# Gate and merge products of a two-layer decoder trunk: from full-height products to two streams on the upper and lower 64 rows

## Time and profile before

| What | Value |
|---|---|
| Time, median of 3 runs (lowest to highest) | 772.97 us (772.43 to 774.43) |
| Profiled execution, its time as the span on the core | 770.6 us |
| TensorE products busy | 750.7 us (97% of the span), 6302 instructions |
| TensorE weight loads busy | 703.4 us (91%) |
| VectorE busy | 566.9 us (74%) |
| ScalarE busy | 404.7 us (53%) |
| GpSimd busy | 130.8 us (17%) |
| Share of TensorE in the chain that ended last | 84%, of VectorE 11% |

### The profile page before, as it was taken

How to read it: one execution, slowest core, us unless ns; L and a number is a source line. 1 busy time by engine, 2 the same in 40 slices (tenths; PEclk the granted TensorE clock), 3 DMA queues, 4 the chain that set the end, 5 groups by cost and what they waited for, 6 DMA issues and landing times.

```text
span 770.6 us, 16973 instructions
## 1 busy us (share of the span) xinstructions
PE 750.7 (97%) x6302; PEld 703.4 (91%) x6302; DVE 566.9 (74%) x1015; ACT 404.7 (53%) x805; POOL 130.8 (17%) x222
## 2 busy tenths in 40 slices
PE   8999999999999999999999989999999999999994
PEld 7997898988889999999869989988988999999993
DVE  4475689998779575665774687999977876766676
ACT  5544277666556444444445455865655563444452
POOL 2331014331100033100600000444011000000033
PEclk9999999999999999999999999999999999999998
DMA  8988456666845688765528774666667455656531
GB/s 315 295 286 263 127 165 182 204 220 220 293 161 169 187 249 276 239 175 181 167 87 249 236 228 146 196 191 208 220 231 282 129 176 185 181 176 189 174 129 56
DMA packets 42938, 154.94 MB, mean 201 GB/s; under 512 B 6640, under 2 KB 7664, under 8 KB 42096
## 3 DMA queue, kind: packets, MB, share of 16 engines
q1 hardware_dynamic: 33952, 115.55, 47.9%
q0 software_dynamic: 8912, 38.37, 14.9%
HBM read 145.77 MB, written 13.34 MB: 206 GB/s over the span
## 4 chain that ended last, share of the span: by engine, by line
PE 84%; DVE 11%; issue 2%; DMA 2%; ACT 1%; SPq 0%; DVEq 0%
PE bank L732 22%; PE bank L733 22%; PE bank L734 22%; PE bank L750 4%; DVE w_lo L1305 2%; PE bank L960 2%; DMA ring<-weights_dram 2%; DVE probs L1520 2%; PE bank L743 1%; PE bank L1001 1%; PE bank L901 1%; DVE probs_t L1535 1%; PE bank L895 1%; PE bank L931 1%; DVE u_max L1495 1%
## 5 line engine op out<-in xcount | busy, mean ns | idle before, releaser
L732 PE MATMUL bank<-x_hi,w_hi 128*128 128x264 f32 x1208 | 350.1, 290 | 1.4 <-DVE w_lo L1305 1.4
L1305 DVE TENSOR_TENSOR w_lo<-ring,w_hi 128x1024 fp32r<-128x1024 f32 x202 | 247.9, 1228 | 136.1 <-ACT w_hi L1103 132.4
L734 PE MATMUL bank<-x_lo,w_hi 128*128 128x264 f32 x1208 | 342.7, 284 | 0.0
L733 PE MATMUL bank<-x_hi,w_lo 128*128 128x264 f32 x1208 | 342.4, 283 | 0.0
L1103 ACT ACTIVATE w_hi<-ring 128x1024 fp32r<-128x1024 f32 x202 | 213.9, 1060 | 54.8 <-DMA ring<-weights_dram 27.1
L732 PEld LDWEIGHTS bank<-x_hi,w_hi 128*128 128x128 f32 x1208 | 227.6, 188 | 5.6 <-issue 3.3
L733 PEld LDWEIGHTS bank<-x_hi,w_lo 128*128 128x128 f32 x1208 | 227.8, 189 | 0.4
L734 PEld LDWEIGHTS bank<-x_lo,w_hi 128*128 128x128 f32 x1208 | 226.8, 188 | 0.0
L732 PE MATMUL bank<-h_rounded,w_hi 128*128 128x264 f32 x352 | 100.3, 285 | 0.2
L733 PE MATMUL bank<-h_rounded,w_lo 128*128 128x264 f32 x352 | 100.2, 285 | 0.0
L1155 ACT ACTIVATE h<-bank 128x264 f32<-128x264 f32 x88 | 35.1, 398 | 75.6 <-PE bank L734 70.0
(11 more groups left out here) (273 smaller groups left out, 1052.4 us busy)
## 6 DMA issues: line engine op xcount, KB each, us to landing
ring<-weights_dram SPq DMA_DIRECT2D x208, 512.0 KB, 4.0
cache_a<-kcmp_dram POOLq DMA_DIRECT2D x32, 128.0 KB, 4.1
cache_b<-vcmp_dram POOLq DMA_DIRECT2D x32, 128.0 KB, 3.9
cache_a<-ksel_dram POOLq DMA_DIRECT2D x32, 128.0 KB, 3.3
cache_b<-vsel_dram POOLq DMA_DIRECT2D x32, 128.0 KB, 3.2
kwin_out_dram<-kwin_dram POOLq DMA_DIRECT2D x8, 512.0 KB, 4.1
vwin_out_dram<-vwin_dram POOLq DMA_DIRECT2D x8, 512.0 KB, 6.0
cache_a<-kwin_dram POOLq DMA_DIRECT2D x2, 2048.0 KB, 11.4
```

The lines of the kernel that those rows point to most:

```text
L732: pe.matmul(out, w_high[:, k0 + k, :], high, start=(k == 0), stop=False)
L733: pe.matmul(out, w_rest[:, k0 + k, :], high, start=False, stop=False)
L734: ins = pe.matmul(out, w_high[:, k0 + k, :], rest, start=False, stop=(k == kn - 1))
L1305: dve.tensor_tensor(w_lo[:, slot % RING], ring[:, slot % RING], w_hi[:, d % HI_RING].bitcast(F32), ALU.subtract).then_inc(w_lo_ready, 1)
```

```diff
--- before.py
+++ after.py
@@ -182,7 +182,29 @@
 SLOTS_OF_STEP = {"dense": 1, "cmp_k": 1, "cmp_v": 1, "gate": 1, "merge": 2, "out": 1, "pre_k": 1, "pre_v": 1}
 COMPRESS = ("cmp_k", "cmp_v", "pre_k", "pre_v")
 SLOT_OF, SLOTS, SPLIT_SLOTS = {}, 0, []
-for _l, _step, _i in STEPS:
+
+
+
+
+LAST_GATE = ("gate", 3 * KT8 - 1)
+RUN = [(s, i, j) for s, i in ORDERS[0] if s in ("gate", "merge") and (s, i) != LAST_GATE
+       for j in range(1 + (s == "merge"))] + [(*LAST_GATE, 0)]
+LAG = 4
+
+
+def slot_steps():
+
+    order = []
+    for l in range(DEPTH):
+        steps = [(l, step, i) for step, i in ORDERS[l]]
+        steps.remove((l, *LAST_GATE))
+        steps.insert(steps.index((l, "merge", KT8 - 1)) + 1, (l, *LAST_GATE))
+        order += steps
+    return order
+
+
+SLOT_STEPS = slot_steps()
+for _l, _step, _i in SLOT_STEPS:
     if _step in SLOTS_OF_STEP and not (_step in ("pre_k", "pre_v") and _i):
         SLOT_OF[_l, _step, _i] = SLOTS
         if _step not in COMPRESS:
@@ -193,6 +215,8 @@
 SPLITS = len(SPLIT_SLOTS)
 HI_RING = 3
 D0, D1, SA, SB, PT0, PT1, OT, MI = range(8)
+RUN_BANKS = (D1, D0, SA, SB, PT0, PT1, OT)
+RUN_FILLS = [(step, i, k) for step, i, j in RUN[:-1] for k in ((0,) if step == "gate" else ((0, 1), (2,))[j])]
 
 
 def banks_of(l, step, i):
@@ -204,9 +228,9 @@
     if step == "dense":
         return [(FIRST_TILES.index(i) if i < len(FIRST_TILES) else i) % 2]
     if step == "gate":
-        return [(KEPT + i) % 2]
+        return [MI] if (step, i) == LAST_GATE else [RUN_BANKS[RUN_FILLS.index((step, i, 0)) % len(RUN_BANKS)]]
     if step == "merge":
-        return [SA, SB, PT0] if i % 2 == 0 else [PT1, OT, MI]
+        return [RUN_BANKS[RUN_FILLS.index((step, i, j)) % len(RUN_BANKS)] for j in range(3)]
     if step == "out":
         return [(KEPT + 3 * KT8 + i) % 2]
     if step in ("turn", "cmp_pv"):
@@ -271,6 +295,9 @@
             for step, i in COMPRESS_STEPS[l].get(n, []):
                 if step in ("cmp_k", "cmp_v"):
                     split[l, step, i] = split.pop((l, "dense", FIRST_TILES[n + 1]))
+        first = SPLIT_NO[SLOT_OF[l, *LAST_GATE]]
+        split[l, *LAST_GATE] = [first, first + 1, first + 2]
+        split[l, "merge", KT8 - 1] = []
         split[l, "norm", 0] = split[l, "out", KT8 - 1]
         split[l, "out", KT8 - 1], split[l, "out", KT8 - 2] = split[l, "out", KT8 - 2], []
     return split
@@ -422,6 +449,7 @@
         output_ready, last_ready, centered = sem("output_ready"), sem("last_ready"), sem("centered")
         scaled, residual = sem("scaled"), sem("residual")
         filled = [sem(f"bank{b}_filled") for b in range(8)]
+        upper_done = sem("upper_rows_done")
         emptied = [sem(f"bank{b}_emptied") for b in range(8)]
         tables_ready = sem("tables_ready")
         ones_ready = sem("ones_ready")
@@ -465,6 +493,8 @@
         def wait_slot(eng, l, step, i, j=None):
 
             s = SLOT_OF[l, step, i] + (SLOTS_OF_STEP[step] - 1 if j is None else j)
+            if step in ("gate", "merge") and (step, i) != LAST_GATE:
+                s += 1
             eng.wait_ge(slots_done, RING + s + 1)
 
         def wait_filled(eng, l, step, i, j=0):
@@ -752,6 +782,53 @@
 
                 def x_tile(k):
                     return x_hi[:, k, :], x_lo[:, k, :]
+
+                def gates_and_merges():
+
+                    each = KT8 * 3
+                    first_slot = SLOT_OF[l, "gate", 0]
+                    banks, weights_of = {}, {}
+
+                    def part_of_product(lower, n):
+
+                        s, k, part = n // each, n % each // 3, n % 3
+                        step, i, j = RUN[s - 1 if lower else s]
+                        rows = slice(HD, P) if lower else slice(0, HD)
+                        last_gate = (step, i) == LAST_GATE
+                        if step == "gate":
+                            b, k0, kn, high, rest = 0, 0, KT8, x_hi[rows, k, :], x_lo[rows, k, :]
+                        elif j == 1:
+                            b, k0, kn, high, rest = 2, 0, KT8, h_r[rows, Y_C_HI + k, :], h_r[rows, Q + k, :]
+                        elif k < 4:
+                            b, k0, kn, high, rest = 0, 0, 4, h_r[rows, Y_A_HI + k, :], h_r[rows, PU + k, :]
+                        else:
+                            b, k0, kn, high, rest = 1, 4, 4, h_r[rows, Y_B_HI + k - 4, :], h_r[rows, CB + k - 4, :]
+                        begins, ends = k == k0 and part == 0, k == k0 + kn - 1 and part == 2
+                        if not lower and k == 0 and part == 0:
+                            weights_of[s % 2] = split_weight_at(first_slot + s)
+                            if (step, i, j) == ("merge", 0, 0):
+                                pe.wait_ge(y_split, len(Y_PARTS) * l + 2)
+                            if (step, i, j) == ("merge", 0, 1):
+                                pe.wait_ge(y_split, len(Y_PARTS) * (l + 1))
+                        opens = begins and lower == last_gate
+                        if opens:
+                            banks[step, i, b] = out_bank(step, i, b)
+                        elif begins and lower:
+                            pe.wait_ge(upper_done, len(RUN_FILLS) * l + RUN_FILLS.index((step, i, b)) + 1)
+                        w_high, w_rest = weights_of[s % 2]
+                        w = (w_high, w_rest, w_high)[part]
+                        ins = pe.matmul(banks[step, i, b][:, 0:T], w[rows, k, :], (high, high, rest)[part],
+                                        start=opens, stop=ends and lower != last_gate, skip_group_check=True)
+                        if ends and not lower and not last_gate:
+                            ins.then_inc(upper_done, 1)
+                        if lower and n % each == each - 1:
+                            ins.then_inc(slots_done, 1)
+
+                    for n in range(len(RUN) * each + LAG):
+                        if n < len(RUN) * each:
+                            part_of_product(False, n)
+                        if n >= LAG:
+                            part_of_product(True, n - LAG)
 
                 for step, i in ORDERS[l]:
                     if step == "dense":
@@ -1032,24 +1109,8 @@
                             pe.wait_ge(pooled, 4 * (l + 1))
                         done(pe.matmul(out[:, 0:T], pr("pool_w", i * P, P), h[:, PU + i, :], start=True, stop=True),
                              step, i)
-                    elif step == "gate":
-                        w = split_weight_at(SLOT_OF[l, step, i])
-                        product(out_bank(step, i)[:, 0:T], w, x_tile).then_inc(slots_done, 1)
-                    elif step == "merge":
-                        w = split_weight_at(SLOT_OF[l, step, i])
-                        if i == 0:
-                            pe.wait_ge(y_split, len(Y_PARTS) * l + 2)
-                        out = out_bank(step, i, 0)
-                        product(out[:, 0:T], w, lambda k: (h_r[:, Y_A_HI + k, :], h_r[:, PU + k, :]), 0, 4)
-                        out = out_bank(step, i, 1)
-                        product(out[:, 0:T], w, lambda k: (h_r[:, Y_B_HI + k, :], h_r[:, CB + k, :]), 4, 4
-                                ).then_inc(slots_done, 1)
-                        w = split_weight_at(SLOT_OF[l, step, i] + 1)
-                        if i == 0:
-                            pe.wait_ge(y_split, len(Y_PARTS) * (l + 1))
-                        out = out_bank(step, i, 2)
-                        product(out[:, 0:T], w, lambda k: (h_r[:, Y_C_HI + k, :], h_r[:, Q + k, :])
-                                ).then_inc(slots_done, 1)
+                    elif step == "gate" and i == 0:
+                        gates_and_merges()
                     elif step == "out":
                         def merge_tile(k):
                             return h_r[:, M_HI + k, :], m_lo[:, k, :]
@@ -1681,7 +1742,7 @@
                             dve.tensor_tensor(z[:, pair, :], x_hi[:, pair, :].bitcast(F32), x_lo[:, pair, :].bitcast(F32),
                                               ALU.add).then_inc(residual, 1)
                             dve.wait_ge(residual, l * (KT8 // 2) + i // 2 + 1)
-                        for j in range(3):
+                        for j in range(2):
                             wait_emptied(dve, l, "gate", 3 * i + j)
                         wait_slot(dve, l, step, i, 0)
                         banks = [bank[FILL[l, step, i, j][0]] for j in range(3)]
@@ -1693,6 +1754,7 @@
                         wait_emptied(dve, l, step, i, 1)
                         link(dve.tensor_tensor(m[:, i, :], m[:, i, :], tmp[:, 0, 0:T], ALU.add))
                         rest_next(step, i, 1)
+                        wait_emptied(dve, l, "gate", 3 * i + 2)
                         wait_slot(dve, l, step, i, 1)
                         emptied_by(dve.tensor_tensor(tmp[:, 1, 0:T], g[:, i % GATE_RING, 2, :], banks[2][:, 0:T], ALU.mult),
                                    step, i, 2)
@@ -1861,8 +1923,11 @@
```

(7 more changed lines are left out.)

## The result

The changed kernel takes 840.01 us (median of 4 runs, 838.05 to 841.85) where the kernel before takes 773.36 us (median of 4): a ratio of 1.0857, 95% interval 1.0827 to 1.0887, 66.65 us more. The forecast was 830 us, in a range of 800 to 846.

A forecast was written before the change was run, and what follows sets the result against it. Weight splits behind later waits were taken to bound gate and merge slots (chain, four pairs, hand-over): 23 us on gates plus 35 us on merges, 58 us on the path that sets the end, gave 830 us, range 800 to 846.

The forecast's parts named there:

- The array gains nothing from pairs: TensorE, gate and merge products: half-height pairs start about 0.12 us apart for 264 columns, against 0.121 us for a full product.
- The ring behind the waits: ScalarE and VectorE, from gate or merge wait to next split weights: 2.60 us gate, 2.84 and 3.64 us merge parts.
- the hand-over: Gate and merge slots: about 0.3 us to hand over, an estimate, added to the chain and four pairs (0.48 us).
- the forecast's sum: Gates and merges of two layers: 46 gates x 0.5 = 23 us, 16 merges x 2.2 = 35 us, together 58 us.
- Lag and slot: Gate and merge waits move one slot later; each slot adds four pairs (0.48 us): 3.4 us a gate, 8.0 a merge.
- The way to the other side: TensorE: two streams hide 0.011 us on each of 1,920 products and the weight split keeps up, 752 us; faster 0.09.

## Why the prediction was right

**The main cause.** The changed kernel takes 840.01 us and loses 66.7 us because ScalarE and VectorE begin to split the next slot's weights too late. They work in order, and the split stands behind a wait for an earlier gate or merge; the lower stream, one slot and four products behind, made each of these waits end that much later, and TensorE ran out of split weights 74 times. With the splits moved one step up in that order, and every pair, lag and later wait left in, the kernel took 774.64 us, 1.0020 (1.0004 to 1.0036) of the time before.

**The array gains nothing from pairs: right.** The forecast read from the scores, which already ran in half-height pairs, that a pair would take about as long as one full product. It takes 0.121 us in the stage, as the full product did. Both halves stream their 264 columns at once, and the columns to stream for a product are as many as before. The Trainium skill, page TensorEngine Tiling (Array Packing), section When to Use Tiling, gives row tiling for a contraction of at most 64. The trace agrees (0.121 us for a pair as for a full product): here the contraction is 512 or 1024, in blocks that already filled all 128 rows, so there was no idle row to fill. The same page of the Trainium skill, section Key Properties, says that a change of tiling mode drains the engine. The trace agrees there too: from the last full product (239.56 us) to the first half one (239.77) are 0.21 us instead of 0.12; at two changes in a layer that is far too little to matter.

**The ring behind the waits: right, in its parts.** The forecast took from the trace of before what follows such a wait: 2.60 us for a gate, 2.84 and 3.64 us for the two parts of a merge. In the changed kernel the part after a merge's second wait runs from 318.22 to 321.86, again 3.64 us, and a gate's from 322.76 to 325.37, 2.61 us. Nothing in it became slower. What changed is the time until the split weights are wanted: nearly 5.8 us before, two whole slots, and afterwards 20 pairs, 2.42 us.

**The term that was mis-sized: the hand-over.** For the way from the last product to the waiting engine and back to TensorE the forecast put about 0.3 us beside the four pairs of 0.48 us, as an estimate. It is 0.43 us: a gate slot takes 3.51 us, and 3.51 - 2.61 - 0.48 = 0.42; the second part of a merge gives 4.55 - 3.64 - 0.48 = 0.43. The trace shows what it is made of. From the start of a slot (317.36 us) to the start of the lower stream's fourth product (317.84) are 0.48 us, what four pairs take: the first two pairs are 0.22 us apart instead of 0.12, and that uses up the step of the fourth. The fourth product itself then runs 0.28 us, VectorE starts 0.10 us after its end, and TensorE starts 0.05 us after the remainder, together 0.43 us. At 74 held slots, 0.13 us more is 9.6 us: about the gap between 830 and 840. Smaller differences nearly cancel: the forecast's sum held 78 slots (46 gates and 16 merges of two), and six gate slots took 3.98 us, because ScalarE there rounds other data before the weights.

**Lag and slot.** The forecast put the lag of four products into the ring. With a lag of eight the kernel took 877.60 us, 37.6 us more; 74 x 4 x 0.121 is 35.8, and some 3 us of the 37.6, an estimate, are a lower granted clock in short stretches of that run. Full-height products with waits one slot later and no lag, on the same seven banks, took 20.8 us more than before. So the later slot alone already empties the supply of weights in places (26 waits instead of 74), and by difference some 46 us of the loss came with the lag and what else the two streams bring; that share was not measured by itself.

**The way to the other side: did not happen.** The forecast gave a small chance to 752 us, if two streams hid the 0.011 us that every product takes beyond its 264 columns at 2.4 GHz. With the splits moved one step up, and so no wait for weights left, a pair took 0.1212 us, where a full product took 0.1208; nothing is hidden.

## What to carry to other kernels

When a result is made to come later, look at what else stands behind the wait for it on the engines that work in order: here the preparation of the next weights, not the result itself, was on the path. Measure in the trace how long the engines take from that wait to the next operand, and compare it with the time until it is wanted, the hand-overs and a pipeline's restart included. Where the order is the only obstacle, put the preparation ahead of the wait before judging the change itself; here the contraction already filled all the rows, so even then the two half-height streams had no columns to save.

## What the runs showed that was not expected

TensorE restarts slower than it runs: after a wait the second pair comes 0.22 us after the first, then every 0.121 us. This is not a matter of pairs: full-height products did the same in the run with later waits on seven banks (310.86 to 311.09 us after a wait for weights, 0.23 us, then 0.12). And a later wait can show up as a wait for something else: with two banks for the gates, the full-height kernel with later waits waited 11.8 us for banks and 6.6 us for weights; with seven banks it waited 11.1 us for weights and was 8.0 us faster (794.72 instead of 802.74 us).
